# Latent attention: projections moved to other query tiles, transposes placed right behind the scores

**Trace summary.** One profiled execution on the slowest core, in us unless ns is written; L12 is line 12 of the kernel. 1 busy time (PEld: TensorE's weight loads), 2 busy tenths in 40 slices (PEclk: granted clock), 3 DMA queues, 4 the chain that ended last, 5 costly groups with the idle time before them and its releaser, 6 DMA issues. The chain is left out here.

```text
span 3381.1 us, 41800 instructions
## 1 busy us (share of the span) xinstructions
PE 3200.5 (95%) x17082; PEld 2723.7 (81%) x17082; DVE 2047.7 (61%) x2416; ACT 1009.5 (30%) x1456; POOL 967.0 (29%) x623
## 2 busy tenths in 40 slices
PE   7998999999899999998888999999999999999997
PEld 7997888999688898877767996666677787888875
DVE  5635664444466544118856554655686766896788
ACT  2113332101233320001022221455432644344644
POOL 3320001333000023334323322100132443445575
PEclk9999999999999999999989999999999999999998
DMA  3120000211100013233241002311261454355443
GB/s 134 44 64 9 21 1 19 77 44 44 33 29 1 7 45 143 101 104 95 83 146 57 1 1 92 86 44 35 97 237 58 140 180 160 119 189 170 149 158 120
DMA packets 111758, 282.12 MB, mean 83 GB/s; under 512 B 15010, under 2 KB 20770, under 8 KB 111552
## 3 DMA queue, kind: packets, MB, share of 16 engines
q1 hardware_dynamic: 107104, 263.19, 23.9%
q10 hardware_dynamic: 4464, 16.25, 1.2%
HBM read 237.37 MB, written 41.42 MB: 82 GB/s over the span
## 5 line engine op out<-in xcount | busy, mean ns | idle before, releaser
L197 POOL CAST w_hi<-w_raw 128x1024 fp32r<-128x1024 f32 x116 | 136.8, 1179 | 1780.7 <-PE psum L210 1112.6
L3595 PE MATMUL psum<-x,w_hi 128*128 128x512 f32 x2016 | 626.0, 392 | 8.3 <-DVE x L3566 3.2
L3595 PEld LDWEIGHTS psum<-x,w_hi 128*128 128x128 f32 x2016 | 378.4, 188 | 93.0 <-issue 6.9
L3595 PE MATMUL psum<-x,w_lo 128*128 128x512 f32 x1008 | 393.0, 390 | 0.0
L696 PE MATMUL psum<-h,w_hi 128*128 128x512 f32 x1024 | 331.8, 406 | 31.2 <-DVE gate_stage L723 17.8
L3480 POOL TENSOR_TENSOR w_lo<-w_sum,w_hi 128x512 fp32r<-128x512 f32 x180 | 251.9, 1407 | 331.2 <-ACT w_hi L3474 331.2
L201 POOL TENSOR_TENSOR w_lo<-w_raw,w_hi 128x1024 fp32r<-128x1024 f32 x116 | 302.8, 2610 | 16.4 <-DVE y L1501 7.2
L696 PEld LDWEIGHTS psum<-h,w_hi 128*128 128x128 f32 x1024 | 190.8, 193 | 83.5 <-issue 25.5
L3595 PEld LDWEIGHTS psum<-x,w_lo 128*128 128x128 f32 x1008 | 189.6, 188 | 39.6
L210 PE MATMUL psum<-hn_hi,w_hi 128*128 128x348 f32 x864 | 189.0, 327 | 17.7 <-DVE hn_lo L407 16.2
L696 PE MATMUL psum<-h,w_lo 128*128 128x512 f32 x512 | 203.6, 398 | 0.0
(11 more groups left out here) (465 smaller groups left out, 6494.3 us busy)
## 6 DMA issues: line engine op xcount, KB each, us to landing
w_raw<-in_w_mlp SPq DMA_DIRECT2D x169, 256.0 KB, 2.9
norm_factor<-in_w_mlp SPq DMA_DIRECT2D x87, 256.0 KB, 2.8
w_raw<-in_w_mlp SPq DMA_DIRECT2D x42, 512.0 KB, 3.4
w_raw<-in_w_in SPq DMA_DIRECT2D x36, 512.0 KB, 3.5
w_raw<-in_w_gates SPq DMA_DIRECT2D x32, 512.0 KB, 3.9
gates_kept<-gate_stage SPq DMA_DIRECT2D x64, 256.0 KB, 2.1
gates<-gates_kept SPq DMA_DIRECT2D x32, 512.0 KB, 3.3
w_raw<-in_w_out SPq DMA_DIRECT2D x24, 512.0 KB, 3.5
```

Of the source, the lines that this page charges most:

```text
L197: self.core.nc.gpsimd.tensor_copy(self.hi[:, g % 2], self.raw[:, g % 2]).then_inc(self.hi_done, 1)
L3595: last = self.core.nc.tensor.matmul(out, one[:, k, :], other[:, k, :], start=(group == 0 and k == 0 and part == 0), stop=(group == second ...
```

**Timings so far.**

| | before |
|---|---|
| median time of 3 runs | 3381.97 us |
| those runs | 3384.65, 3381.97, 3373.53 us |
| span of the profiled execution | 3381.1 us |
| TensorE matmuls busy | 3200.5 us (95%) |
| VectorE busy | 2047.7 us (61%) |
| ScalarE busy | 1009.5 us (30%) |
| score products, first layer to last layer | 285.8 to 1153.9 us |

**Task.**

```python
def mla_mix(c_q, c_kv, k_r, q_norm_w, w_uq, kv_norm_w, w_ukv, cos, sin):
    q = (rms_norm(c_q, q_norm_w) @ w_uq).reshape(B, L, MLA_HEADS, dq)          # 128 plain + 64 rotated
    q = jnp.concatenate([q[..., :QK_NOPE_DIM],
                         apply_rope(q[..., QK_NOPE_DIM:], cos[None, :, None], sin[None, :, None])], axis=-1)
    kv = (rms_norm(c_kv, kv_norm_w) @ w_ukv).reshape(B, L, MLA_HEADS, QK_NOPE_DIM + V_HEAD_DIM)
    k_nope, v = kv[..., :QK_NOPE_DIM], kv[..., QK_NOPE_DIM:]
    k_rope = apply_rope(k_r, cos[None], sin[None])
    ...
    def attend(qb):
        s = jnp.einsum('bqhd,bkhd->bhqk', qb, k).astype(jnp.float32) * scale
        p = jax.nn.softmax(s, axis=-1).astype(v.dtype)
        return jnp.einsum('bhqk,bkhd->bqhd', p, v)
```

**Modification.** Six of the nine tiles get other jobs, the steps ahead of tile 0 now hold those that the first head needs early, the second load of a head's weights waits for "qn" instead of "qr", and in each step the transposes of the preceding tile stand ahead of the jobs on TensorE; their read-outs (the high half on ScalarE, the low half on VectorE) stand ahead of the jobs' read-outs.

```diff
 def head_jobs(s):
     n, i = divmod(s, NH)
-    jobs = {0: [("qr", n, 1), ("qn", n, 1)], 1: [("pv", n - 1, 2)], 2: [("v", n, 0), ("v", n, 1)],
-            3: [("v", n, 2), ("qn", n, 2)], 4: [("pv", n, 0)], 5: [("qr", n, 2), ("kn", n + 1, 0)],
-            6: [("kn", n + 1, 1), ("kn", n + 1, 2)], 7: [("pv", n, 1)], 8: [("qr", n + 1, 0), ("qn", n + 1, 0)]}
+    jobs = {0: [("kn", n + 1, 0), ("kn", n + 1, 1)], 1: [("pv", n - 1, 2)], 2: [("v", n, 0), ("v", n, 1)],
+            3: [("v", n, 2), ("qr", n, 2)], 4: [("qn", n, 2), ("pv", n, 0)], 5: [("qr", n + 1, 0)],
+            6: [("qn", n + 1, 0)], 7: [("kn", n + 1, 2), ("pv", n, 1)], 8: [("qr", n + 1, 1), ("qn", n + 1, 1)]}
     return [job for job in jobs[i] if 0 <= job[1] < MLA_HEADS]
...
-    steps = range(-4, tiles + 2)
+    steps = range(-NH, tiles + 2)
...
-                sp.wait_ge(job_done, number["qr", n - 2, 2] + 1)
+                sp.wait_ge(job_done, number["qn", n - 2, 2] + 1)
...
         @block.tensor
...
+                if 1 <= s <= tiles:
+                    transposes(s - 1)
                 for job in head_jobs(s):
                     work(job)
-                if 1 <= s <= tiles:
-                    transposes(s - 1)
...
         @block.scalar
...                                     accum_out=total[:, s % 2:s % 2 + 1]).then_inc(exp_done, 1)
+                if 1 <= s <= tiles:
+                    x = s - 1
+                    act.wait_ge(turned_done, x + 1)
+                    if x % 3 == 0 and x:
+                        act.wait_ge(job_done, number["pv", (x - 1) // NH, (x - 1) % NH // 3] + 1)
+                    nc.scalar.activation(pT_hi[...], turned, ACT.Copy).then_inc(turned_hi, 1)
                 for job in head_jobs(s):
...
-                if 1 <= s <= tiles:
-                    (the same lines, behind the jobs)
...
         @block.vector
...                                     prob[s % 2][:], inv[:, b], None, ALU.mult).then_inc(prob_ready, 1)
+                if 1 <= s <= tiles:
+                    x = s - 1
+                    dve.wait_ge(turned_hi, x + 1)
+                    nc.vector.tensor_tensor(pT_lo[...], turned, pT_hi[...], ALU.subtract).then_inc(turned_saved, 1)
                 for job in head_jobs(s):
...
-                if 1 <= s <= tiles:
-                    (the same lines, behind the jobs)
```

More of the change, by code:

```diff
@@ L1172, in _ @@
                                          accum_out=total[:, s % 2:s % 2 + 1]).then_inc(exp_done, 1)
+                if 1 <= s <= tiles:
[3 more added lines that the diff above has]
+                        act.wait_ge(job_done, number["pv", (x - 1) // NH, (x - 1) % NH // 3] + 1)
+                    nc.scalar.activation(pT_hi[:, :, x % 3 * HT:(x % 3 + 1) * HT].rearrange("p (b t) n -> p b t n", b=3),
+                                         turned, ACT.Copy).then_inc(turned_hi, 1)
                 for job in head_jobs(s):
@@ L1233, in _ @@
                     nc.vector.tensor_scalar(prob[s % 2][:], prob[s % 2][:], inv[:, b], None, ALU.mult).then_inc(prob_ready, 1)
+                if 1 <= s <= tiles:
+                    x = s - 1
+                    cols = slice(x % 3 * HT, (x % 3 + 1) * HT)
+                    dve.wait_ge(turned_hi, x + 1)
+                    nc.vector.tensor_tensor(pT_lo[:, :, cols].rearrange("p (b t) n -> p b t n", b=3), turned,
+                                            pT_hi[:, :, cols].rearrange("p (b t) n -> p b t n", b=3).bitcast(F32),
+                                            ALU.subtract).then_inc(turned_saved, 1)
                 for job in head_jobs(s):
```

**Estimate beforehand.** TensorE sets the time; 14 us more idle over eight heads, some 2.5 us a layer in the last head, about 1 us back, were summed to some +15 us: 3396 us, range 3376 to 3411.

**After the run.** Run time went up by 0.64%.

The changed kernel takes 3402.53 us, the median of 4 runs (3394.82 to 3405.62); the kernel before took 3378.66 us in the runs beside it. The ratio is 1.0064, 95% interval 1.0044 to 1.0084: slower by 0.64%, some 22 us.

What follows compares the result with a forecast made beforehand.

Steps and rivals of the forecast that it cites:

- The waits for queries: Score products' waits for rotated queries (5.4 us) and plain low halves (5.0 us) should go, about 10 us a layer.
- Tiles 3 and 5: Both end in a rotated-query product; TensorE should stall about 1.2 to 1.5 us at each, transposes waiting for the read-out.
- ScalarE holds the read-out: In tiles 4 and 7, until the value product is done; pushes the next maximum back by about 1 us.
- light tiles: Tiles 5 and 6, with one "qr" and one "qn", then wait 0.7 to 1.2 us.
- 1.7 us for each of eight heads: Some 4.3 us of TensorE idle per head against 2.6 before, 14 us more over eight heads.
- 2.5 us more in the last head of each layer: Last head keeps four tiles with no projection or value product instead of two: some 2.5 us a layer more.
- 1 us back in the steps ahead of tile 0: The prologue, ahead of the first head's tile 0, gives back about 1 us.
- Strongest way to the other side: ScalarE and VectorE keep up; removed waits save 10 us in each of two layers, near 3362 us; faster: 0.15.

**Why the kernel became slower, and the prediction beside it.**

**The main cause is the new place of the transposes and of their read-outs, not the new assignment.** With the assignment alone the kernel took 3368.9 us, 10 us less than before; with the placement alone it took 3426.4 us, 46 us more by the ratio; with both, 3402.5 us. A steady head of nine tiles took 64.0 us before, 62.1 with the assignment alone, 68.5 to 70.1 with the placement alone and 66.0 with both. The assignment's gain is real, and the placement takes back twice as much in a steady head (3.9 us against 1.9) and more than three times as much in the whole kernel (34 us against 10).

**How the placement costs.** The step of a tile holds its scores and, now right behind them, the transposes of the tile before it; by the transposes of tile 4 those in its step are meant. The transposed probabilities have one set of three PSUM banks. Before, the jobs stood between a tile's scores and the transposes, and gave VectorE the time to empty these banks. With the assignment alone the read-out ahead of tile 4's transposes ends at 375.9 us and the transposes begin at 380.4, without a wait. In the changed kernel only one score product, some 2.5 us, stands between a rotated-query product and the next transposes, while VectorE needs 3.8 us for the rotation, the scaling and the read-out: the transposes of tile 4 stood 1.56 to 1.58 us in each of the first layer's four heads, those of tile 6 0.74 in both steady heads, and in one layer the transposes waited 10.6 us for read-outs, against 0.9 before. When the rotation was cut to one operation, which leaves TensorE's work as it was, the first wait fell to 0.36 us, the second was gone, and the kernel took 3381.6 us, 21 us less than the whole change. The read-outs cost by their place too: with the transposes alone put back behind the jobs a steady head still took 66.9 us, since projections then waited 0.5 to 0.8 us for banks that VectorE emptied late. With the transposes early and the read-outs late it took 69.6 to 71.3 us (one run each).

On the order of work, the Trainium skill, page "PSUM — Partial Sum Buffer", section "Engine vs sequencer instructions", says that ScalarE and VectorE take their queues strictly in order and that matmuls start and complete in program order. The trace agrees: while the transposes of tile 6 stood 0.74 us, until 395.71 us, the projection behind them, for which VectorE had emptied the bank at 389.63, did not start either; it began at 396.63. The Trainium skill, page "Perfetto Trace Analysis", section "Optimization Strategy", says that a gap that repeats steadily on the engine that should be full can mean too little SBUF or PSUM for the next tile; the 1.57 us at the same tile of every head fits, but no run here had a second set of banks. By this trace one alone would not have removed the whole wait: the projection behind tile 4's transposes also needs a bank that VectorE emptied only at 379.28 us, behind the read-out.

**"The waits for queries, about 10 us a layer, should go."** Right: the scores' waits for rotated and plain queries, 5.4 and 5.0 us in the first layer, are both gone after the change. This is the assignment's merit; with the placement alone they rose to 14.1 and 11.5 us.

**"Tiles 3 and 5 end in a rotated-query product and should each stall TensorE 1.2 to 1.5 us."** Right in cause: the next transposes stood 1.57 us behind tile 3, and 0.74 behind tile 5, where the scores had already waited 0.61 us for the exponential. The times that the forecast gave, 3.7 us of VectorE against one score product of 2.6, make 1.1 us and not 1.2 to 1.5.

**"ScalarE holds the read-out behind the value product, which delays the next maximum by about 1 us, and light tiles then wait 0.7 to 1.2 us for the exponential."** Right about the hold and the delay: ScalarE stood 3.90 us at tile 4, and the maximum of tile 5 began at 389.54 us, 0.8 us after its scores. The waits are smaller, and in sum no longer than without the hold: behind the light tiles 5 and 6 the scores waited 0.61 and 0.33 us, 0.94 together, and with the assignment alone 0.22 and 0.72, the same together. In the whole layer the scores waited 12.2 us for exponentials, against 3.8 before, but 10.3 with the assignment alone; 6.8 of the 12.2 fall in the last head.

**The sum.** The forecast was some 15 us more: 1.7 us for each of eight heads, 2.5 us more in the last head of each layer, where four tiles have no job, and 1 us back in the steps ahead of tile 0, which prepare the first head. These terms add up to between 17 and 18 us, not 15. The measured difference is 22 us by the ratio, 24 by the medians, and 23.0 in the two attentions of the profiled executions: inside the range of the forecast, and above the written sum. Worked out from the start times in the timelines, the attentions became longer by (us):

| part | forecast, both layers | first layer | second layer |
|---|---|---|---|
| first projection to first scores | -1 | 1.9 | 2.2 |
| first three heads | 10.2 (six of 1.7) | 7.6 | 4.5 |
| last head, first scores to the product behind the last scores | 8.4 (two of 1.7 and 2.5) | 1.2 | 2.0 |
| that product to the first residual sum | none | 2.1 | 1.5 |
| sum | 17.6 | 12.8 | 10.2 |

The steady heads were nearly right: 2.0 us longer instead of 1.7 (64.0 us long before the change, not the 62.6 that the forecast took), with 4.0 us of waits where it had 4.3. The first three heads of the first layer hold, besides, a stretch of low clock that fell on the second layer in the kernel before (tile 2 of the first head: 8.33 us against 6.79, then 6.77 against 8.34).

Three terms were off. The steps ahead of tile 0 do not give back 1 us but take about 2 more in each layer, because two projections (1.93 us each) moved there. The same two are missing from the last head, which the forecast left out, so that head grew by less than forecast; that these two errors nearly cancel is luck. And the product behind the attention, for which the forecast had nothing, ran at a lower clock (below).

TensorE's idle time in the last head grew by 5.1 and 4.3 us (from 7.9 and 8.8 to 13.1), near the 4.2 of the forecast (1.7 and 2.5), but only in part for its reason. More than half of the growth is one wait behind the last scores, where TensorE waited 4.2 us for the last exponential, against 1.4. That wait was 1.4 us with the assignment alone, 4.2 with the placement alone, 4.2 with only the read-outs early and 1.4 with only the transposes early, so it comes with the early read-outs. The timeline of the changed kernel at the end of the first layer's attention shows how:

```profile
540.17 1.25 DVE L1238 TENSOR_TENSOR pT_lo<-psum,pT_hi 116x1044 fp32r<-116x1044 f32 x1 [0.97 <-ACT pT_hi L1178]
541.33 0.51 DVE L1246 TENSOR_TENSOR last<-psum,kept_slots 128x348 f32<-128x348 f32 x1
...
541.76 2.39 DVE L328 TENSOR_TENSOR mix_lo<-mix,mix_hi 128x1044 fp32r<-128x1044 f32 x2
544.07 1.24 DVE L1217 TENSOR_REDUCE softmax_small<-psum 116x1 f32<-116x1044 f32 x1
...
545.53 1.13 ACT L1170 ACTIVATE prob<-psum,softmax_small 116x1044 f32<-116x1044 f32 x1 [3.46 <-DVE softmax_small L1219]
...
546.80 1.24 PE L210 MATMUL psum<-mix_hi,w_hi 128*128 128x348 f32 x3 [4.16 <-ACT prob L1170]
```

The last scores are done at 541.4 us. VectorE, held behind the read-out that waits for the value product, still has that read-out, a product and 2.4 us of preparation for the output projection ahead of the last maximum, which begins at 544.07. The wait is 2.7 us longer in each layer than before.

**"Strongest way to the other side: only the removed waits count, 3362 us."** This is near what the assignment alone gives, 3368.9 us. Its condition, that ScalarE and VectorE keep up, holds with the old placement and fails with the new one.

What stays open: how much of the 3.9 us per head between the assignment alone and the whole change is ScalarE's hold. With the rotation cut to one operation, and the hold as long as ever, a steady head was still 1.1 us longer than with the assignment alone (63.2 against 62.1); which part of this is the hold's is not shown. A second set of tiles for the transposed probabilities might remove the hold; that was not tried.

**What to carry to other kernels.**

Where engines run in order and a buffer has one set, the work between its producer's two turns is what hides its emptying; moving the producer forward takes that cover away. So count the consumer's whole queue (here 3.8 us of rotation, scaling and read-out) against what is left in between (2.5 us). Split a change that moves two things before judging it: here one half gains 10 us and the other loses 34 on top of it. And where work leaves one stretch, look for the stretch that it enters. A read-out that is moved forward also pushes back everything behind it on its engine; here that showed most at the end of the stage, where no other work covered it (4.2 us against 1.4).

**What the runs showed of the hardware.**

A wait cost more than its length where the granted clock of TensorE was low behind it. Granted clock and busy times of the changed kernel, behind the 4.16 us wait at the end of the first attention:

```profile
546.80:551.30 4.50, 4.50 (x15) 4.50 (x16) 2.12 (x3) 0.88 (x1) 0.00 (x0) 0.50 0.00 0
551.30:562.00 10.70, 10.70 (x72) 10.68 (x72) 5.47 (x6) 5.11 (x6) 0.00 (x0) 1.00 0.01 2
```

The clock stands at 0.50, the lower level of 1.2 GHz, for 4.5 us, and the first six groups of products take 5.0 us (546.80 to 551.82) where they took 3.0 before the change (539.65 to 542.62). From that first product to the residual sum the changed kernel took 2.1 us more in the first layer and 1.5 in the second. But the kernel before had falls of its own in the same layer, earlier in its last head: the granted clock was 0.50 from 518 to 520 us and 0.57 from 524 to 528. The Trainium skill, page "TensorE: Matmul & The Clock Gate", section "What's actually happening", says that the throttled clock is the default and that activity releases it; the trace agrees, the clock is back at 1.00 after 4.5 us of unbroken products. With only the transposes early the fall came inside a head too: tile 4 took 13.89 us in one head and 12.21 in the next with the same work. In the first, behind a 2.46 us wait, the granted clock was 0.79 over this stretch:

```profile
385.00:393.00 8.00, 5.90 (x25) 4.54 (x26) 4.65 (x8) 2.13 (x4) 0.00 (x0) 0.79 0.06 16
```

and the projection after the transposes took 3.48 us instead of 1.93. In the next head the wait was as long, 2.44 us, and the clock stayed at 1.00 (451 to 459 us), so a wait of this length does not bring a fall each time.
